# Load order at the start, halved tiles at the end, and matmuls without a reader in TensorE's pauses

**Profiler page.** How to read it: one execution, slowest core, us unless ns; L and a number is a source line. 1 busy time by engine, 2 the same in 40 slices (tenths; PEclk the granted TensorE clock), 3 DMA queues, 4 the chain that set the end, 5 groups by cost and what they waited for, 6 DMA issues and landing times.

```text
span 282.7 us, 4638 instructions; the slowest of 8 cores (278.7 to 282.7 us)
## 1 busy us (share of the span) xinstructions
PE 257.5 (91%) x1768; PEld 140.0 (50%) x1768; DVE 180.0 (64%) x287; ACT 151.8 (54%) x267; POOL 60.2 (21%) x105
## 2 busy tenths in 40 slices
PE   3376999899899999999999899999999999999980
PEld 1175557657444454444566554545444544454430
DVE  1434244455499999999953595357573874767592
ACT  1343734988832459752299726825716634261453
POOL 0129543534500000007100002102202211121232
PEclk9999989999999899999999999999999999999998
DMA  6999999400799463529399029131435532635324
GB/s 132 310 336 340 327 286 332 129 1 2 85 200 193 148 102 95 92 78 205 70 167 165 5 40 326 27 131 74 150 104 196 212 130 106 215 111 211 151 112 184
DMA packets 22952, 44.37 MB, mean 157 GB/s; under 512 B 9649, under 2 KB 13361, under 8 KB 22802
## 3 DMA queue, kind: packets, MB, share of 16 engines
q1 hardware_dynamic: 21154, 38.90, 45.0%
q0 software_dynamic: 1488, 4.85, 11.0%
q10 hardware_dynamic: 288, 0.33, 0.3%
HBM read 38.00 MB, written 10.93 MB: 173 GB/s over the span
## 4 chain that ended last, share of the span: by engine, by line
PE 64%; ACT 13%; DVE 11%; issue 5%; POOL 3%; DMA 2%; SPq 0%; DVEq 0%; ACTq 0%
PE PS L377 59%; PE PS L381 5%; ACT WT L359 5%; DVE PL L373 3%; ACT HG L428 3%; DMA XA<-xp 2%; DVE HG L373 2%; DVE XR L362 2%; POOL STAT L362 2%; ACT HT L359 2%; DVE PA L362 2%; ACT JUNKB L428 1%; DVE XF L362 1%; ACT LNOT L359 1%; POOL STAT L366 1%
## 5 line engine op out<-in xcount | busy, mean ns | idle before, releaser
L377 PE MATMUL PS<-HT,WIN 128*128 128x512 bf16 (+1 forms) x832 | 149.9, 338 | 4.1 <-ACT HT L359 3.1
L377 PEld LDWEIGHTS PS<-HT,WIN 128*128 128x128 bf16 x832 | 72.3, 101 | 69.5 <-issue 6.5
L366 POOL TENSOR_SCALAR STAT<-STAT 128x1 f32<-128x1 f32 (+2 forms) x34 | 14.1, 414 | 112.9 <-ACT JUNKB L428 71.9
L373 DVE SCALAR_TENSOR_TENSOR HG<-XA,STAT,GB 128x1024 bf16<-128x1024 f32 x16 | 21.9, 1371 | 24.9 <-POOL STAT L362 20.6
L428 ACT ACTIVATE JUNKB<-XR 128x1024 bf16<-128x1024 f32 x13 | 13.8, 1058 | 44.6 <-DVE XR L362 44.6
L359 ACT ACTIVATE WT<-WTAB,PP 128x384 bf16<-128x384 f32 x64 | 33.6, 606 | 0.0
L362 DVE TENSOR_TENSOR XR<-PS,XR 128x512 f32<-128x512 f32 x32 | 22.0, 688 | 17.8 <-PE PS L377 17.8
L377 PE MATMUL PS<-WOUT,PL 128*128 128x512 bf16 x128 | 32.9, 379 | 0.0
L377 PE MATMUL PS<-WOUT,MIXC 128*128 128x512 bf16 x128 | 32.9, 379 | 0.0
L359 ACT ACTIVATE HT<-PS 128x1024 bf16<-128x1024 bf16 x16 | 16.4, 1024 | 17.9 <-PE PS L381 17.7
L377 PEld LDWEIGHTS PS<-WOUT,MIXC 128*128 128x128 bf16 x128 | 12.5, 98 | 15.1
(11 more groups left out here) (107 smaller groups left out, 275.4 us busy)
## 6 DMA issues: line engine op xcount, KB each, us to landing
XA<-xp SPq DMA_DIRECT2D x16, 512.0 KB, 16.0
XR<-xp SPq DMA_DIRECT2D x16, 512.0 KB, 3.6
yp<-XR SPq DMA_DIRECT2D x13, 512.0 KB, 2.8
STG<-w_in SPq DMA_DIRECT2D x12, 512.0 KB, 15.8
vdram<-VST SPq DMA_DIRECT2D x4, 520.0 KB, 5.4
VS<-vdram SPq DMA_DIRECT2D x4, 520.0 KB, 5.8
WIN<-w_in POOLq DMA_DIRECT2D x2, 1024.0 KB, 15.9
WOUT<-w_out POOLq DMA_DIRECT2D x1, 2048.0 KB, 20.2
```

Of the source, the lines that this page charges most:

```text
L366: S.op(eng, lambda e: e.tensor_scalar(out=out, in0=a, scalar1=s1, scalar2=None, op0=op0), reads=reads, writes=writes)
L373: S.op('dve', lambda e: e.scalar_tensor_tensor(out=out, in0=a, scalar=s, in1=b, op0=op0, op1=op1), reads=reads, writes=writes)
L377: S.op('pe', lambda e: e.matmul(out, lhsT=lhsT, rhs=rhs, start=start, stop=stop), reads=reads, writes=writes)
```

**Old kernel.**

- time, median of 3 runs: 283.54 us (282.57 to 283.54)
- the profiled execution: 284.08 us
- its span, slowest core (core 3): 282.7 us
- spans of the 8 cores: 278.7 to 282.7 us
- TensorE matmul busy: 257.5 us, 91%
- VectorE, ScalarE, GpSimd busy: 180.0, 151.8, 60.2 us

**Computes.**

```python
h = rms_norm(x, norm_g)
proj = jnp.einsum('btd,de->bte', h, w_in)  # (B, T, D_IN)
u, g_pool, v_a, v_b, g_conv = jnp.split(proj, [...], axis=-1)
pooled = multiscale_pool(u_ext, p0, T)              # trailing-window mean minus the token
pooled = einsum(pooled, pool_mix) * pool_scale
pool_out = jax.nn.silu(g_pool) * pooled
v = v_a * jax.nn.sigmoid(v_b)  # GLU
c = causal_dwconv(v_ext, dw_w, dw_b)                # 31 taps
c = jax.nn.silu(layer_norm(c, ln_g, ln_b))
c = jnp.einsum('btc,ce->bte', c, pw_w) + pw_b
conv_out = jax.nn.silu(g_conv) * c
y = x + jnp.einsum('bte,ed->btd', jnp.concatenate([pool_out, conv_out], axis=-1), w_out)
# then a final rms_norm of y
```

**Patch.** The loads of frame tiles 1, 2 and 3 come ahead of weights; the calls of the first group are ordered anew, with 16, 6 and 22 matmuls of the identity by itself into a part of a PSUM bank that is overwritten later (`warm`). The second v unit moves ahead of tiles 4 and 5. `u_h` moves behind the transposes of tile 15, and the issues of the loads of PMW and WIN 12 to 19 behind `pre(15)`. The last four tiles instead of the last three go in halves; a tile's two scalings are queued one by one, each behind a square of the next tile, and tile 14 is stored in halves too.

```diff
+            def warm(n):
+                for _ in range(n):
+                    mm(PSB_[bs[3][0]][:, 384:512], IDB[:], IDB[:], True, True, ['IDB'], [bs[3][1]])
...
-            for i, p in enumerate(range(NPH - 3, NPH)):
+            for i, p in enumerate(range(NPH - 4, NPH)):
...
                         accum_out=STAT[:, c:c + 1]), reads=[pk, 'STAT'], writes=[ssk, 'JUNKB'])
-                    if i == 0 and hf == 0:
+                    if pend_scale:
+                        pend_scale.pop(0)()
+                    if i == 0 and hf == 1:
                         fin_pend()
                     tt(XF[i][:, sl], xr[:, sl], FGB[:, sl], ALU.mult, [pk, 'FGB'], [fk])
                     if hf == 0:
                         ts(STAT[:, sc:sc + 1], STAT[:, sc:sc + 1], EPS_RMS, ALU.add, [ssk], [ssk], eng='pool')
-                        if pend_scale:
-                            pend_scale.pop()()
...
-                def scale(i=i, p=p, rs=rs, rsk=rsk):
-                    for hf in range(2):
...
+                def scale(hf, i=i, p=p, rs=rs, rsk=rsk):
+                    sl = slice(hf * 512, hf * 512 + 512)
+                    fk = 'XF%d_%d' % (i, hf)
+                    if p == NPH - 1 and hf == 1:
+                        ts(XF[i][:, sl], XF[i][:, sl], rs, ALU.mult, [fk, rsk], [fk])
+                    else:
+                        act(XF[i][:, sl], XF[i][:, sl], AF.Copy, [fk, rsk], [fk], scale=rs)
+                    if p >= NPH - 2:
+                        S.op('act' if p == NPH - 1 and hf == 0 else 'sp',
+                             lambda e: e.dma_start(out=yp_d[p][:, sl], in_=XF[i][:, sl]),
+                             reads=[fk], writes=['o_yp%d_%d' % (p, hf)], dma='stl%d%d' % (p % 2, hf))
+                    elif hf == 1:
...
         load_x(0)
         load(ID32[:], id_d, 'ID32', 'c_id', 'act')
+        load_x(1)
         stage_win(8, 'sp')
         stage_win(9, 'sp')
-        load_x(1)
+        load_x(2)
         stage_win(10, 'sp')
+        load_x(3)
         stage_win(11, 'sp')
-        load_x(2)
-        load_x(3)
...
         pre(0)
         cast_win(8, 'dve')
+        warm(16)
+        pre(1)
+        trans(0)
         cast_win(9, 'dve')
-        trans(0)
-        pre(1)
-        utile(0, (0, 1))
         cast_win(10, 'dve')
+        warm(6)
+        utile(0, (0,))
+        trans(1)
+        utile(0, (1,))
+        utile(1, (0, 1))
+        pre(2)
+        utile(0, (2,))
+        utile(1, (2,))
         cast_win(11, 'dve')
-        trans(1)
-        utile(0, (2, 3))
-        utile(1)
-        pre(2)
         pre(3)
+        warm(22)
         trans(2)
+        warm(0)
+        utile(0, (3,))
+        utile(1, (3,))
+        utile(2, (0, 1))
         trans(3)
-        utile(2)
+        utile(2, (2, 3))
         utile(3)
         uout()
...
         v_unit(0, 0)
+        v_unit(0, 1)
         pre(4)
         pre(5)
         cast_win(3, 'pool')
         cast_win(7, 'pool')
-        v_unit(0, 1)
+        v_unit(0, 2)
         trans(4)
-        v_unit(0, 2)
...
         pre(13)
-        S.op('pool', lambda e: e.dma_start(out=PMW[:], in_=pmw_d), writes=['PMW'], dma='wpm')
-        load_win(12, 16, 'wgp')
-        load_win(16, 20, 'wgc')
-        u_h()
         pre(14)
...
         pre(15)
+        S.op('pool', lambda e: e.dma_start(out=PMW[:], in_=pmw_d), writes=['PMW'], dma='wpm')
+        load_win(12, 16, 'wgp')
+        load_win(16, 20, 'wgc')
         trans(13)
...
         trans(15)
+        u_h()
         pool_sample()
```

More of the change, by code:

```diff
@@ L527, in out @@
                     held.discard(bs[c][0])
-            return tile, out
+            return (tile, out, warm) if q == 0 else (tile, out)
         def v_unit(q, c):
@@ L807, in last_tiles @@
                 tt(rs, STAT[:, sc:sc + 1], NEGH[:, 0:1], ALU.pow, ['SSL%d' % sc, 'NEGH', 'STAT'], [rsk], eng='pool')
-                def scale(i=i, p=p, rs=rs, rsk=rsk):
-                    for hf in range(2):
[L811 to L820, removed]
+                def scale(hf, i=i, p=p, rs=rs, rsk=rsk):
[10 more added lines that the diff above has]
+                    elif hf == 1:
                         S.op('sp', lambda e: e.dma_start(out=yp_d[p], in_=XF[i][:]), reads=['XF%d_0' % i, 'XF%d_1' % i],
                              writes=['o_yp%d' % p], dma='st%d' % (p % 6))
-                pend_scale.append(scale)
-            pend_scale.pop()()
+                pend_scale += [lambda f=scale: f(0), lambda f=scale: f(1)]
+            while pend_scale:
+                pend_scale.pop(0)()
         def fin2(p, rs, rsk):
@@ L867, in build_program @@
         JUNKB = at(0, "JUNKB", (128, 1024), BF16)[0]
-        XF = [at(16384 + 4096 * i, "XF%d" % i, (128, 1024), F32)[0] for i in range(3)]
+        XF = [at(16384 + 4096 * i, "XF%d" % i, (128, 1024), F32)[0] for i in range(4)]
         S.op('pool', lambda e: e.memset(NEGH[:], -0.5), writes=['NEGH'])
@@ L894, in build_program @@
         gain()
-        utile, uout = u_tiles(0)
+        utile, uout, warm = u_tiles(0)
         pre(0)
         cast_win(8, 'dve')
+        warm(16)
+        pre(1)
+        trans(0)
         cast_win(9, 'dve')
-        trans(0)
-        pre(1)
-        utile(0, (0, 1))
         cast_win(10, 'dve')
+        warm(6)
[6 more added lines that the diff above has]
+        utile(1, (2,))
         cast_win(11, 'dve')
-        trans(1)
-        utile(0, (2, 3))
-        utile(1)
-        pre(2)
         pre(3)
+        warm(22)
         trans(2)
+        warm(0)
+        utile(0, (3,))
+        utile(1, (3,))
+        utile(2, (0, 1))
         trans(3)
-        utile(2)
+        utile(2, (2, 3))
         utile(3)
@@ L1083, in build_program @@
                 p = 4 * q + pq
-                if p == NPH - 3:
+                if p == NPH - 4:
                     last_tiles()
@@ L1115, in build_program @@
         outs = ['o_ys', 'o_st']
-        outs += ['o_yp15_0', 'o_yp15_1'] + ['o_yp%d' % p for p in range(NPH - 1)]
+        outs += ['o_yp%d_%d' % (p, hf) for p in (NPH - 2, NPH - 1) for hf in range(2)] + ['o_yp%d' % p for p in range(NPH - 2)]
         S.op('sp', None, reads=outs)
```

**Predicted.** In the first 80 us TensorE lacks normalised tiles, not speed. Start, middle and end sum as 283.5 - 3 - 0.3 - 1 = 279.2, put at 279.4 us for a residue of the VectorE stretch; range 277.2 to 281.9.

**After the run.** Run time went down by 1.3%.

The changed kernel takes 279.35 us (median of 4 runs, 279.20 to 280.54) where the kernel before took 283.49 us (4 runs on the same chip): a ratio of 0.9868, 95% interval 0.9841 to 0.9895, or 3.7 us by the ratio. The profiled execution took 279.20 us; the span of its slowest core (core 6) is 278.1 us, and the eight spans lie between 275.8 and 278.1 us.

A forecast was written before the change was run, and what follows sets the result against it.

The forecast's parts named there:

- the start: Up to tile 3's transposes: chain steps about 3.5 us earlier by earlier load and reordered squares; 3 us of it counted.
- the middle: Tiles 13 to 15 and VectorE's 80 to 140 us: descriptor work moved, u_h fills a TensorE wait; 0.3 us gained.
- the end: Last tiles: tile 15's second square goes first and VectorE loses a step and its backlog; together about 1 us gained.
- the earlier chain: Serial steps to tile 3's transposes: tile 1's HG ends at 13.3 instead of 16.84 us, later steps about 3.5 us earlier.
- an earlier start is worth what it moves: TensorE has little idle time from 25.8 to 276 us, so an earlier start counts fully if nothing behind it binds.
- The moved descriptor work: Issues for PMW and WIN (0.76 and 1.53 us) leave the chain of tiles 13 and 14; part of the 0.3 us.
- The prediction named this: VectorE, busy over 95% of 80 to 140 us, has its first job wait for u_h; gain counted only 0.3 us.
- The two terms: At the end: tile 14's second scaling (0.71 us) out of the way, VectorE spared a 1.28 us step; together about 1 us.
- the granted clock of 0.86 at 30 to 40 us: Part of the rival: clock dips grow, loads bind to 50 us, late pooling costs 1 us; 285 us, slower 0.04.

**Why the prediction was right.**

The time was forecast at 279.4 us and measured at 279.35, but the sum got there by terms that were off in both directions, and that they cancelled is luck: the start and the middle brought 2.9 us less than forecast, the end and a term that was left out 2.3 us more.

**The main cause.** The gain of 3.7 us has two parts that were shown alone. The end by itself, put into the kernel before, gives a ratio of 0.9928: 2.0 us. Filling TensorE's pause of 2.18 us ahead of tile 3's transposes in the kernel before, with 36 matmuls that nobody reads and with no work moved, gives 0.9954: 1.3 us. The 0.4 us left is what the earlier start brings net: up to the first v unit's tanh it is 2.3 us (23.39 to 21.08 us from the first square, against cores without a drop of the clock), and from there to the output projection the moved calls cost 1.9 us (151.92 to 153.81). That the parts add up is a sum; no kernel with the new end and the filled pause alone was run, and each part is known to some half a microsecond.

So what the reordered start brings, its costs taken off, comes mostly from leaving no such pause behind the clock's rise. In the old order the granted clock fell to 1.2 GHz on 1, 4 and 7 of 8 cores in the profiles of the kernel before, of the end alone and of idle matmuls in other pauses; with the pause filled on none, in the changed kernel on none. A core that falls is about 1.4 us late from there to the end, and the metric is the slowest core: in 36 of 38 runs of the kernel before that was a core with a low mean clock (0.988 or less). The Trainium skill, "TensorE: Matmul & The Clock Gate", Part 1, says that "the default state is throttled, and activity releases the throttle"; the trace agrees, with eight transposes at 1.03 us ahead of the rise, 0.62 behind it and 1.03 again after a fall.

**Start, forecast 3 us by the earlier chain: 2.3 us.** The mechanism was right: tile 1's HG ended 2.7 us earlier counted from the first square (9.10 and 6.38 us, medians over cores). It needed the load and the order of the calls together; the loads alone gave 1.0007, the calls without them no more than the end. In the kernel before tile 1's square started right behind tile 0's copy, with no wait for its load, so the weight loads ahead of it held nothing up there. Tile 3's HG came 1.8 us earlier, not 3.5: 0.3 us went where tile 1's transposes now stand behind eight projection matmuls, and 0.5 us to a GpSimd addition in the chain, 1.75 us where it had been 1.24; the 0.5 us more by the first v unit's tanh came behind it (6.01 to 5.52 us). That an earlier start is worth what it moves was right too: with the old loads under the new calls the first v unit and the first output matmul both came 2.0 us later.

**Middle, forecast 0.3 us gained: 1.9 us lost. This is the step that failed.** The sum put nothing for the moved v unit. With it ahead of tile 4, the square of tile 4 waits behind a second tanh and TensorE waits 1.03 us for tile 5's HG, where the kernel before had no wait; to the fourth v unit 1.1 us are lost (read from the rows; this order was not put back alone). The moved descriptor work was right, and worth 0.4 us up to tile 15's copy (30.80 to 30.40 us), with u_h in either place. Behind it 1.2 us are lost: VectorE's first job waits 2.15 us for u_h, and TensorE's wait for PL, which VectorE makes from the pooled frames, grew near 136 us from 0.47 to 1.64 us. The prediction named this and under-sized it. With u_h alone put back the wait was 0.83 us and the stretch to the first output matmul 0.9 us shorter, so that much is the place of u_h; 0.3 us stay open (the kernel with the filled pause, which moves no call, takes 0.3 us longer there too).

**End, forecast 1 us: 2.0 us.** Tile 15's second square no longer waits behind tile 14's second scaling, and VectorE's backlog is gone; from the last matmul to the end it takes 5.97 us instead of 7.84 (medians over cores). The two terms were added too low; which of them was not run apart.

**The clock, forecast nothing: 1.3 us.** The prediction saw the granted clock of 0.86 at 30 to 40 us only as a risk that might grow. That was the level of 0.81 on one die, which shows in one profile of nine, so whether the change bears on it is open. The falls to half clock, which the slowest core of that profile did not have and the sum did not count, were the cost that the change took away. The 44 idle matmuls as such were left out of the sum, and the runs do not contradict it: without them the changed kernel gave 0.9890 (0.9844 to 0.9936), not to be told from 0.9868. Whether they keep a core from falling now and then, as one of eight did without them, was not settled.

**What to carry to other kernels.**

Read the granted clock core by core, and beside every fall look for TensorE's last pause: where the metric is the slowest core, a pause of 2 us can cost another 1.4 us in the matmuls behind it, and filling that one pause may be cheaper than reordering the start. Matmuls that only raise the clock early are wasted, or harmful, if pauses follow. And measure an earlier start stretch by stretch, apart from the calls that are moved with it: here a start 2.0 us earlier arrived whole at the output projection, while two moved calls, a v unit ahead of a tile and u_h put into TensorE's pause, cost some 2 us, because other engines then began their work later.

**What the runs showed of the hardware.**

- Pause and fall: in the nine profiles 14 of 72 core records fall to half clock ahead of the last matmul. Every one of the 14 has a TensorE pause of 1.9 to 2.2 us behind the first rise, and the fall comes in it or within 1.3 us of its end. The pause is not enough: seven cores of the kernel before had pauses of 1.7 to 2.2 us there and did not fall to half.
- A third level: cores 0 to 3 of the kernel before, one die, were granted 0.81 for 7.5 to 8.7 us from about 32.5 us on, two of them again for 4.7 us near 92 us. The Trainium skill, "TensorE: Matmul & The Clock Gate", Part 1, tells of a peak-current limiter that takes a whole die to 13/16 and holds it while dense matmuls last. The level and the whole die agree; here it was let go after 8.7 us at most with TensorE still busy (9.84 of the 10 us from 40 us on, core 3, let go at 40.2), and no other profile of this case shows it, so the measurement differs on how long it holds.
- First tile: the same first load lands so that the first square starts at 5.4 to 8.5 us, depending on core and execution. It moves a core's whole start by up to 3 us, so stretches were compared from the first square on.
